# Delta rule: query products and transposed keys and values made in the merging steps of the chain

### What does this kernel compute?

```python
kk = jnp.einsum('bihk,bjhk->bhij', kc, kc)
a = jnp.where(strict, kk * gamma * jnp.transpose(bc, (0, 2, 1))[..., None], 0.0)
...
sol = lax.linalg.triangular_solve(a + eye, rhs, left_side=True, lower=True, unit_diagonal=True)
...
v_new = u - jnp.einsum('bhik,bhkv->bhiv', w, s)
qk = jnp.where(incl, jnp.einsum('bihk,bjhk->bhij', qc, kc) * gamma, 0.0)
...
o = jnp.einsum('bhik,bhkv->bhiv', qh, s) + jnp.einsum('bhij,bhjv->bhiv', qk, v_new)
...
s = jnp.exp(g_last)[..., None, None] * s + jnp.einsum('bhjk,bhjv->bhkv', kh, v_new)
```

### What does the change do?

At the start of the chain TensorE makes the key products alone. The four query products of a group follow the `v` products of merging step 0, its eight transposes those of merging step 1. VectorE scales them (`ptg`; `ktg`, `vtg`) in the turns before `x` of the same steps. The decay matrix `D1` is thus read later, so group norm, which wrote its means there, puts them into the two tiles `rtl` and `vnw` of the recurrence, read as float32.

```diff
 def pe_chain(E, blk, tau, g):
-            bk = E.take(("kk", key), 1, "n0", key); bqk = E.take(("qk", key), 1, "ptg", key); bt = E.take(("kt", key), 1, "vtg", key)
+            bk = E.take(("kk", key), 1, "n0", key)
             for hh in range(4):
                 h = g * 4 + hh
                 ks = GK[:, h * TB + c0: h * TB + c0 + 128]
-                E.e.matmul(pb(bk, 128, hh * 128), lhsT=ks, rhs=ks, start=True, stop=True)
-                E.e.matmul(pb(bqk, 128, hh * 128), lhsT=ks, rhs=GQ[:, h * TB + c0: h * TB + c0 + 128], start=True, stop=True)
-                E.e.transpose(pbb(bt, 128, hh * 128), ks, ident_b[:])
-                ins = E.e.transpose(pbb(bt, 128, 512 + hh * 128), GV[:, h * TB + c0: h * TB + c0 + 128], ident_b[:])
+                ins = E.e.matmul(pb(bk, 128, hh * 128), lhsT=ks, rhs=ks, start=True, stop=True)
...
                 ins.then_inc(*K.to("v_mm", (key, l)))
+                if l == 0:
+                    b = E.take(("qk", key), 1, "ptg", key)
+                    for hh in range(4):
+                        h = g * 4 + hh
+                        ins = E.e.matmul(pb(b, 128, hh * 128), lhsT=GK[...], rhs=GQ[...], start=True, stop=True)
+                    ins.then_inc(*K.to("qk_mm", key))
+                if l == 1:
+                    b = E.take(("kt", key), 1, "vtg", key)
+                    for hh in range(4):
+                        h = g * 4 + hh
+                        E.e.transpose(pbb(b, 128, hh * 128), GK[...], ident_b[:])
+                        ins = E.e.transpose(pbb(b, 128, 512 + hh * 128), GV[...], ident_b[:])
+                    ins.then_inc(*K.to("kt_mm", key))
...
 def dve_chain(E, blk, tau, g):
             if before:
-                E.wait_ge("mo", (before, 2)); E.wait_ge("rec_mm", before)
+                E.wait_ge("mo", (before, 2))
             E.e.tensor_tensor(out=N0[g][:, :], ...).then_inc(*K.to("n0", key))
-            E.e.tensor_tensor(out=PTg[:, sl], in0=pb(K.bank(("qk", key))), in1=D1[:, sl], op=ALU.mult)
-            E.e.tensor_tensor(out=h3(KtG[:, sl]), ...)
-            E.wait_ge("kn_ri", blk)
-            E.e.tensor_tensor(out=h3(VtG[:, sl]), ...)
...
             for l in range(3):
                 yield
+                if l == 0:
+                    E.wait_ge("qk_mm", key)
+                    if before:
+                        E.wait_ge("rec_mm", before)
+                    E.e.tensor_tensor(out=PTg[:, sl], in0=pb(K.bank(("qk", key))), in1=D1[:, sl], op=ALU.mult)
+                if l == 1:
+                    E.wait_ge("kt_mm", key); E.wait_ge("kn_ri", blk)
+                    E.e.tensor_tensor(out=h3(KtG[:, sl]), ...)
+                    E.e.tensor_tensor(out=h3(VtG[:, sl]), ...)
                 yield
                 E.wait_ge("x_mm", (key, l))
...
+        MU = [t[:, :].bitcast(F32) for t in (rtl, vnw)]
 def act_gn(E, blk):
-                    E.wait_ge("n0", ((blk, NT - 1), 1)); E.wait_ge("ptg", ((blk, NT - 1), 1)); E.wait_ge("ktg", ((blk, NT - 1), 1))
-                E.e.activation(out=D1[:, hf * 512:(hf + 1) * 512], in_=pb(K.bank(("gm", key))), func=AF.Copy)
+                    E.wait_ge("n0", ((blk, NT - 1), 1)); E.wait_ge("vn_mm", ((blk, 0), 1)); E.wait_ge("rec_mm", ((blk, 0), 1))
+                E.e.activation(out=MU[hf], in_=pb(K.bank(("gm", key))), func=AF.Copy)
```

More of the change, by code:

```diff
@@ L119 @@
                      ("chain_dve", "n0 ptg ktg vtg wa wb mo lv_a lv_b x_a x_b ttf"), ("chain_act", "n0t lv_ca lv_cb v1 v2"),
-                     ("chain_pe", "kk_mm n0t_mm lv_mm v_mm x_mm"), ("rec_pe", "ks_mm vn_mm rec_mm"), ("rec_dve", "rt0 rtl vnw sgm sgu"),
+                     ("chain_pe", "kk_mm n0t_mm lv_mm v_mm x_mm qk_mm kt_mm"), ("rec_pe", "ks_mm vn_mm rec_mm"), ("rec_dve", "rt0 rtl vnw sgm sgu"),
                      ("rec_act", "og sgb"), ("bnorm_act", "rn_sq rn_ln rn_rs gn_b gn_sq gn_mu gn_ln gn_rs"),
@@ L1636, in pe_chain @@
                 ins.then_inc(*K.to("v_mm", (key, l)))
+                if l == 0:
+                    b = E.take(("qk", key), 1, "ptg", key)
+                    for hh in range(4):
+                        h = g * 4 + hh
+                        ins = E.e.matmul(pb(b, 128, hh * 128), lhsT=GK[:, h * TB + c0: h * TB + c0 + 128], rhs=GQ[:, h * TB + c0: h * TB + c0 + 128], start=True, stop=True)
+                    ins.then_inc(*K.to("qk_mm", key))
[3 more added lines that the diff above has]
+                        h = g * 4 + hh
+                        E.e.transpose(pbb(b, 128, hh * 128), GK[:, h * TB + c0: h * TB + c0 + 128], ident_b[:])
+                        ins = E.e.transpose(pbb(b, 128, 512 + hh * 128), GV[:, h * TB + c0: h * TB + c0 + 128], ident_b[:])
+                    ins.then_inc(*K.to("kt_mm", key))
                 yield
@@ L1658, in dve_chain @@
             if before:
-                E.wait_ge("mo", (before, 2)); E.wait_ge("rec_mm", before)
+                E.wait_ge("mo", (before, 2))
             E.e.tensor_tensor(out=N0[g][:, :], in0=pb(K.bank(("kk", key))), in1=GBm[:, sl], op=ALU.mult).then_inc(*K.to("n0", key))
-            E.e.tensor_tensor(out=PTg[:, sl], in0=pb(K.bank(("qk", key))), in1=D1[:, sl], op=ALU.mult).then_inc(*K.to("ptg", key))
-            E.e.tensor_tensor(out=h3(KtG[:, sl]), in0=h3(pbb(K.bank(("kt", key)), 512)), in1=gsm[:, 32 + g * 4:36 + g * 4].unsqueeze(2).to_broadcast([128, 4, 128]),
-                              op=ALU.mult).then_inc(*K.to("ktg", key))
-            E.wait_ge("kn_ri", blk)
-            E.e.tensor_tensor(out=h3(VtG[:, sl]), in0=h3(pbb(K.bank(("kt", key)), 512, 512)), in1=gsm[:, 48 + g * 4:52 + g * 4].unsqueeze(2).to_broadcast([128, 4, 128]),
-                              op=ALU.mult).then_inc(*K.to("vtg", key))
             yield
@@ L1693, in dve_chain @@
                 yield
+                if l == 0:
+                    E.wait_ge("qk_mm", key)
+                    if before:
+                        E.wait_ge("rec_mm", before)
+                    E.e.tensor_tensor(out=PTg[:, sl], in0=pb(K.bank(("qk", key))), in1=D1[:, sl], op=ALU.mult).then_inc(*K.to("ptg", key))
+                if l == 1:
+                    E.wait_ge("kt_mm", key); E.wait_ge("kn_ri", blk)
+                    E.e.tensor_tensor(out=h3(KtG[:, sl]), in0=h3(pbb(K.bank(("kt", key)), 512)), in1=gsm[:, 32 + g * 4:36 + g * 4].unsqueeze(2).to_broadcast([128, 4, 128]),
+                                      op=ALU.mult).then_inc(*K.to("ktg", key))
+                    E.e.tensor_tensor(out=h3(VtG[:, sl]), in0=h3(pbb(K.bank(("kt", key)), 512, 512)), in1=gsm[:, 48 + g * 4:52 + g * 4].unsqueeze(2).to_broadcast([128, 4, 128]),
+                                      op=ALU.mult).then_inc(*K.to("vtg", key))
                 yield
@@ L1872, in act_gn @@
                 if hf == 0:
-                    E.wait_ge("n0", ((blk, NT - 1), 1)); E.wait_ge("ptg", ((blk, NT - 1), 1)); E.wait_ge("ktg", ((blk, NT - 1), 1))
-                E.e.activation(out=D1[:, hf * 512:(hf + 1) * 512], in_=pb(K.bank(("gm", key))), func=AF.Copy).then_inc(*K.to("gn_mu", key))
+                    E.wait_ge("n0", ((blk, NT - 1), 1)); E.wait_ge("vn_mm", ((blk, 0), 1)); E.wait_ge("rec_mm", ((blk, 0), 1))
+                E.e.activation(out=MU[hf], in_=pb(K.bank(("gm", key))), func=AF.Copy).then_inc(*K.to("gn_mu", key))
                 yield
@@ L1892, in dve_gn @@
                     E.wait_ge("su_kd", (blk, NT - 1))
-                E.e.tensor_tensor(out=var, in0=D1[:, hf * 512:(hf + 1) * 512], in1=D1[:, hf * 512:(hf + 1) * 512], op=ALU.mult).then_inc(*K.to("gn_m2", key))
+                E.e.tensor_tensor(out=var, in0=MU[hf], in1=MU[hf], op=ALU.mult).then_inc(*K.to("gn_m2", key))
                 E.wait_ge("gn_m2", key)
@@ L1906, in dve_gn_apply @@
             or4 = OR[:, hf * 4 * TB:(hf + 1) * 4 * TB].rearrange("p (h c t) -> p h c t", c=2, t=TB)
-            rep = lambda t: t[:, hf * 512:(hf + 1) * 512].rearrange("p (h t) -> p h t", t=TB).unsqueeze(2).to_broadcast([128, 2, 2, TB])
+            rep = lambda t: t.rearrange("p (h t) -> p h t", t=TB).unsqueeze(2).to_broadcast([128, 2, 2, TB])
             E.wait_ge("gn_mu", key)
-            E.e.tensor_tensor(out=or4, in0=or4, in1=rep(D1), op=ALU.subtract).then_inc(*K.to("gn_o", (blk, hf, 0)))
+            E.e.tensor_tensor(out=or4, in0=or4, in1=rep(MU[hf]), op=ALU.subtract).then_inc(*K.to("gn_o", (blk, hf, 0)))
             E.wait_ge("gn_rs", key); E.wait_ge("gn_o", (blk, hf, 0))
-            E.e.tensor_tensor(out=or4, in0=or4, in1=rep(GBm), op=ALU.mult).then_inc(*K.to("gn_o", (blk, hf, 1)))
+            E.e.tensor_tensor(out=or4, in0=or4, in1=rep(GBm[:, hf * 512:(hf + 1) * 512]), op=ALU.mult).then_inc(*K.to("gn_o", (blk, hf, 1)))
             E.wait_ge("gn_o", (blk, hf, 1)); E.wait_ge("gate", (blk, "rg", 7)); E.wait_ge("gn_mm", key)
```

### What did one profiled run look like?

The page is one execution under the profiler, slowest core; times in us unless marked ns, Lnnn a source line. Parts: engine busy times, 40 slices in busy tenths (PEclk is TensorE's granted clock), DMA queues, the critical chain, the costliest instruction groups (busy, mean ns, idle before and its releaser), DMA issues.

```text
span 2878.2 us, 57110 instructions; the slowest of 8 cores (2840.0 to 2878.2 us)
## 1 busy us (share of the span) xinstructions
PE 2099.0 (73%) x19157; PEld 1727.6 (60%) x19157; DVE 1644.3 (57%) x3378; ACT 1333.2 (46%) x3162; POOL 158.6 (6%) x297
## 2 busy tenths in 40 slices
PE   3765555667677888768877697767876787788777
PEld 2544444555466667656766576656764676667666
DVE  1424554746346665776567665666566656665632
ACT  1444564356332663356435554356335633764231
POOL 1100000000000000000001001000001000000000
PEclk8877675789888999889988998889987998899888
DMA  9896898298875635683668455763667355735544
GB/s 184 199 227 147 199 201 215 96 208 186 154 207 188 210 111 178 221 264 111 198 216 258 153 181 198 242 226 107 207 220 250 131 176 199 260 111 195 190 137 171
DMA packets 147657, 541.91 MB, mean 188 GB/s; under 512 B 19200, under 2 KB 21456, under 8 KB 146496
## 3 DMA queue, kind: packets, MB, share of 16 engines
q1 hardware_dynamic: 117648, 412.06, 43.3%
q0 software_dynamic: 29728, 126.19, 20.7%
HBM read 541.78 MB, written 75.83 MB: 215 GB/s over the span
## 4 chain that ended last, share of the span: by engine, by line
PE 43%; DVE 19%; DMA 16%; issue 10%; ACT 9%; DVEq 1%; SPq 0%; POOL 0%; ACTq 0%; POOLq 0%
PE PS L445 20%; DMA wslot<-scr 6%; PE PS L454 6%; PE PS L2122 5%; DMA WA_p<-cmv 3%; DVE tmpA_p L1354 2%; DMA wslot<-w_in 2%; DMA scr<-wslot 2%; DMA XF_p<-sgdn 2%; DVE hnT_p L429 1%; PE PS L853 1%; PE PS L1620 1%; PE PS L1621 1%; DVE WA_p L1690 1%; DMA mkp<-OG_p 1%
## 5 line engine op out<-in xcount | busy, mean ns | idle before, releaser
L445 PE MATMUL PS<-hnT_p,wslot 128*128 128x256 bf16 x7424 | 950.3, 289 | 217.6 <-DVE hnT_p L429 67.0
L445 PEld LDWEIGHTS PS<-hnT_p,wslot 128*128 128x128 bf16 x7424 | 750.8, 103 | 361.8 <-issue 242.9
L1354 DVE SCALAR_TENSOR_TENSOR tmpA_p<-CIN_p,CF,tmpA_p 128x256 f32<-128x256 f32 x576 | 272.6, 483 | 185.4 <-ACT CIN_p L1291 143.0
L2122 PE MATMUL PS<-wslot,FA_p 128*128 128x256 bf16 x1408 | 180.1, 289 | 53.0 <-DVE FA_p L2231 38.6
L2231 DVE TENSOR_TENSOR FA_p<-tmpA_p,PS 128x256 bf16<-128x256 f32 x176 | 73.8, 419 | 204.5 <-PE PS L445 124.7
L2122 PEld LDWEIGHTS PS<-wslot,FA_p 128*128 128x128 bf16 x1408 | 142.1, 103 | 79.1 <-issue 56.4
L1620 PE MATMUL PS<-WA_p,WB_p 128*128 128x128 bf16 (+1 forms) x512 | 104.9, 262 | 63.5 <-ACT WA_p L1724 22.2
L454 PE MATMUL PS<-wslot,FA_p 128*128 128x256 bf16 x1024 | 136.1, 289 | 9.7 <-issue 5.3
L2176 ACT ACTIVATE tmpA_p<-PS 128x256 f32<-128x256 f32 x176 | 67.5, 383 | 159.9 <-PE PS L445 159.7
L454 PEld LDWEIGHTS PS<-wslot,FA_p 128*128 128x128 bf16 x1024 | 103.6, 104 | 36.8 <-issue 20.9
L1731 ACT ACTIVATE N_p<-PS 128x512 bf16<-128x512 f32 x96 | 57.1, 595 | 136.2 <-PE PS L1635 97.2
(11 more groups left out here) (436 smaller groups left out, 4358.7 us busy)
## 6 DMA issues: line engine op xcount, KB each, us to landing
wslot<-scr SPq DMA_DIRECT2D x652, 512.0 KB, 4.9
wslot<-w_in POOLq DMA_DIRECT2D x36, 512.0 KB, 15.2
scr<-wslot SPq DMA_DIRECT2D x36, 512.0 KB, 12.1
XF_p<-cmk POOLq DMA_DIRECT2D x32, 512.0 KB, 6.8
wslot<-scr SPq DMA_DIRECT2D x32, 384.0 KB, 5.9
ORX_p<-xp POOLq DMA_DIRECT2D x8, 1024.0 KB, 6.8
XF_p<-xp POOLq DMA_DIRECT2D x8, 1024.0 KB, 6.2
yp<-XF_p POOLq DMA_DIRECT2D x8, 1024.0 KB, 5.0
```

What stands on the lines that cost most here:

```text
L445: ins = E.e.matmul(pb(b, ntok), lhsT=wv(t, k, ncols, j * 128, 128), rhs=src[:, k * ntok:(k + 1) * ntok], start=(k == 0), stop=(k == nk - 1))
L1354: E.e.scalar_tensor_tensor(out=CACC[r][:], in0=CIN[cc % 8][:, i:i + TB], scalar=cw[:, i * 24 + cc:i * 24 + cc + 1], in1=CACC[r][:], op0=AL ...
L2122: ins = E.e.matmul(pb(b, WC)[0:P.tw, :], lhsT=P.FA[:, kk * P.tb + tau * P.tw: kk * P.tb + (tau + 1) * P.tw], rhs=wv(tiles[g][1], k, WC, 0, ...
```

### What were the times without the change?

| | before |
|---|---|
| time, median of 3 (lowest to highest) | 2886.67 us (2878.68 to 3043.76) |
| span of the profiled execution | 2878.2 us |
| TensorE busy | 2099.0 us, 73% |
| VectorE busy | 1644.3 us, 57% |
| ScalarE busy | 1333.2 us, 46% |
| chain that ended last | TensorE 43%, VectorE 19%, DMA 16%, issue 10%, ScalarE 9% |
| spans of the cores | 2840.0 to 2878.2 us, clock 0.857 to 0.865 |

### What happened to the run time?

Change in run time: -0.41%.

The changed kernel took 2873.61 us (median of 20 runs) against 2885.15 us before (20 runs). The ratio is 0.9959, 95% interval 0.9942 to 0.9976: about 12 us less (5 to 17).

The account below looks back on a forecast made before the run. The prediction took VectorE's queue to bound the start of first chunks. Idle time 17.3 us plus 4.5 of TensorE's issue minus a 4 us charge gave 18 us less, 2869 us, range 2842 to 2894.

Parts of the forecast that it names:

- The queue of VectorE: Start of first chunks: masks queue behind eight scalings, six serving only the recurrence; TensorE's idle time of 17.3 us goes.
- The sum for first chunks: First chunks: 17.3 us idle time gone, about 4.5 us of TensorE's issue gained, 4 us charged; 18 us less.
- second chunks gain nothing much in sum: Second chunks: TensorE is busy with filler through the start, group norm's load on VectorE meets the moved work; counted zero.
- a wait of 0.23 us for ScalarE: Start of second chunks: TensorE was said to wait only 0.23 us, so the shift frees nothing large there.
- the charge: First chunks: 0.5 us each, 4 us in all, for moved work that doesn't fit into the merging steps' gaps.
- a gap of 2.57 us: Merging steps: VectorE's gap while waiting for ScalarE's copies in turn, said to take most of what is moved in.
- The way to the other side: All 16 chunks: moved operations ahead of VectorE's filler and x subtractions cost 58 us unhidden against 22 gained; 2923 us.
- the loads of weights swallow some of the gain: Chain: weight loads, 6% of the chain for one group, may swallow some of the 18 us gain.

### Why was the prediction right in its direction and size, and where a step missed?

The forecast was 2869 us, 18 us less than before; 2873.61 us were measured, and 12 us less by the ratio (0.9959, interval 0.9942 to 0.9976). The forecast's range, 2842 to 2894 us, also holds the time before, so that the number fell into it says little. The stretches of the chain say more.

In what follows the start is the stretch of a chunk from its first key product to its first doubling product, and the merging steps are the stretch from the first merging product to the end of the chain; the times per chunk are means of the eight cores in blocks 1 to 7.

**The main cause.** At the chain's start in first chunks VectorE scaled four products for each of two groups, 0.60 us apart, and the masks that the first doubling step needs stood behind all eight. Six of the eight were only needed much later. With them gone, TensorE's wait for the masks fell from 17.3 us (7 times) to 0.5 us on core 0, and the start went from 9.3 to 5.6 us. Putting three operations per group of the same size back into VectorE's queue, and nothing else, took the start back to 8.5 us and the kernel from a ratio of 0.9959 to 1.0034: the whole gain was lost, and a little more. Putting TensorE's 24 products back alone took it to 7.0 us. The queue of VectorE was the cause there, as forecast. The Trainium skill, "DVE: scalar operands, raw-bit mode, write accounting and state across instructions", section "Flops that outlive an instruction", says that VectorE's queue is one queue that runs in order. These traces agree: the first mask product needs only what the first scaling wrote, and yet it started 5.39 us after it before the change, again 5.39 us with the operations put back (1328.87 - 1323.48), and 2.23 us with the change (1315.31 - 1313.08).

**What was right.** The sum for first chunks. It took 17.3 us of idle time and 9 us of TensorE's issue from the start, 26 us in all. Measured were 26.0 us in the seven blocks 1 to 7 (3.7 per chunk). It gave back 4 us for VectorE's work that doesn't fit and 4.5 us, half of the 9, where TensorE is busy, 8.5 us in all. The merging steps there grew by 9.2 us (1.3 per chunk). The balance is 16.8 us less, against 17.8 forecast. It was also right that second chunks gain nothing much in sum: their start fell by 1.4 us and their merging steps grew by 1.2 us, since TensorE was busy in the start throughout (9.20 of 9.20 us, then 7.90 of 7.90) and the products mostly changed place. The row that the forecast took for this, a wait of 0.23 us for ScalarE, doesn't show it: it is of a later doubling step (1421.60 us), while the first doubling product came at 1414.06, at the end of a start without idle time:

```profile
1414.06 0.22 PE L1620 MATMUL PS<-WA_p,WB_p 128*128 128x128 bf16 x1
```

**The steps that missed** are the stretches for which the sum had no term.

- The stretch from the chain's end to the last state update grew by 5.7 us in all, 0.8 us per first chunk (30.0 to 30.8 us). It lay between +2.2 and +5.1 us in the runs with scalings, products or waits left out. Its length goes with the granted clock: in first chunks the mean clock of this stretch was 0.906 before and 0.887 after the change, and over the traces of all eight kernels it was shortest where the clock was highest (30.0 us at 0.906) and longest where it was lowest (31.2 us at 0.868). That points at the clock for a part of it; what makes the clock differ is open.
- The second chunk of the first block lost 3.5 us in its merging steps, and nothing (0.0) with the scalings left out. The forecast counted zero for second chunks and had no place for this one.

**Where the mechanism of the charge was too simple.** The forecast held that a gap of 2.57 us, which VectorE showed in the merging steps, takes most of what is moved in. The gap took one scaling (0.6 us), and the rest of the wait moved in front of the first of the moved scalings: 20.4 us on core 0, where before it was 22.4 us in front of the retention's product. So that wait is no new cost. Of the 21.4 us that the merging steps lost in all 16 chunks, taking out the scalings alone gave back 6.3 us (3.5 of them in the one chunk above), taking out VectorE's waits for the products as well 5.1, and taking out the products as well 9.5, which left +0.5. By these figures the largest part in the merging steps is 24 small products on TensorE, which stand ahead of work that the chain needs: 0.5 us per first chunk, less than half of their issue of 1.3 us, and 0.9 per second one. The clock doesn't explain the growth in first chunks, as it was higher after (0.945 before, 0.965 after in the merging steps); in second chunks it was a little lower (0.928, then 0.915) and may have a share. For the whole kernel the split is not settled: leaving out the scalings gave 19 us by the ratio (about 8 to 30), and the waits and the products on top of that 4 us each, within the noise.

**Sum.** Start -36.2, doubling +1.0, merging +21.4, recurrence +5.7, all else +2.7 us: -5.4 us in the mean of the cores of the two profiled executions, where the slowest core gained 8.5 us. Why the slowest core gains more than the mean wasn't tried; the repeated runs, 5 to 17 us, are compatible with both. With group norm's means in other buffers alone the kernel took 0.9989 of the time before (0.9945 to 1.0032) and its start stayed at 9.3 us: that part made the move possible and isn't what shortened the start.

The way to the other side, 3.6 us of VectorE per chunk unhidden or 58 us in all, did not come about: the scalings cost 6.3 us in the merging steps of all 16 chunks, and 19 us by the ratio of the whole kernel. That the loads of weights swallow some of the gain, as the forecast feared, isn't seen: their largest group had 6% of the chain that ended last before and 5% after.

### What carries over to other kernels?

In an engine's in-order queue, look for work that only a later stage needs and that stands ahead of what the next stage waits for; the gain is the idle time of the waiting engine in that place, read from the view of who waited for it. Charge the place where the work goes on each engine separately: a gap of the engine that consumes it hides at most that engine's part, and small matmuls put ahead of the chain's own cost part of their issue time again (here 0.5 of 1.3 us in first chunks and 0.9 in second ones, in stretches that TensorE filled to 74 and 87% before). Moving issue time between two stretches in which TensorE has little room is nearly a sum of zero, here -1.4 and +1.2 us. Add a term for every chunk and every stretch behind the place of the change, too: here they took 5.7 and 3.5 us of a forecast gain of 18.

### What did the runs show of the hardware that wasn't expected?

- In an in-order queue a wait can change its place and stay the same size. VectorE waited 22.4 us in front of the retention's product before, 20.4 us in front of the moved scaling with the change, and 20.6 us in front of the retention's product again with the scalings left out. Removing VectorE's two waits per group for the moved products, with the same operations left, shortened the merging steps by 5.1 us over the kernel, which is not far above the scatter of about 3 us.
- Small matmuls with a fresh weight load each were issued every 0.055 us (16 in 0.89 us, at a granted clock of 1.00, the 2.4 GHz level). The Trainium skill, "TensorE: Matmul & The Clock Gate", section "Wait — 56ns, not 53.3ns?", states 55.6 ns from start to start of back-to-back matmuls at this level with 128 columns; the trace agrees.
- VectorE's products of 512 columns take 0.68 us each by the profile, but one starts 0.60 us after the other: in a queue the later figure is the price.
